# Sparse attention of a two-block transformer: the stage in which eight heads attend to selected keys, reordered from single units to pairs of units

## The chip, the cores and the metric

The program runs on one core of a Trainium2 chip. The metric is the device time of one execution in microseconds (us). Engines are named as in the profile: PE is the matrix engine (PEld its weight loads), DVE the vector engine, ACT the scalar engine, POOL and SP issue the DMAs.

## The reference

A first block (gated convolution, dilated attention) is followed by a second block; the change lies in the second block's sparse attention. 512 tokens, 8 query heads of 64, 2 key/value heads. An index score picks 128 keys for each query, and attention runs over these:

```python
score = jnp.where(allowed[None], score, -jnp.inf)
top_s, top_i = lax.top_k(score, k_sel)
...
s = jnp.einsum('bqgrd,bqkgd->bqgrk', q_blk, kg).astype(jnp.float32) * att_scale
p = jax.nn.softmax(s, axis=-1).astype(vg.dtype)
return jnp.einsum('bqgrk,bqkgd->bqgrd', p, vg)
```

Beside it stand an mLSTM branch and gated projections: `ga` and `gb` are gate projections of the normed input N, `pb` is the projection of the mLSTM output, which is multiplied by sigmoid(gb), and `pa` that of the attention output.

## The kernel before

All work is float32. A dense product (a "tile", 128 output rows by 512 tokens) is made of 24 matmuls on a high and a low part of weights and inputs (`tile`, line 1731). Its weights come through a ring of four slots: SP loads `w_raw`, ACT writes `w_hi` and `w_lo` (`prep`), POOL issues a DMA that finishes `w_lo`. ACT prepares three tiles ahead.

The stage in question is stage 10. Its 32 units are (query block b of 128, chunk c, half): `SPARSE_UNITS` runs over b first, so units 0 to 7 have b = 0 and one key block of 128, units 24 to 31 have b = 3 and four. Instead of gathering keys, the kernel adds a bias of -1e30 to every key that was not picked. A unit u goes through:

- scores on PE, both units of a pair together (`two_scores`, line 2201, on the two row halves), into bank 4 + u % 2;
- `masked(u)` on DVE (line 1523): adds the bias, takes the row maximum into `ds_P`, signals `m_done`;
- `exps(u)` on ACT (line 905), signals `e_done`;
- `normalise(u)` on DVE (lines 1532, 1533), signals `p_done`;
- transposes on PE (line 2285) into bank 6 + u % 2, signal `t_done`;
- a copy to `ds_PT` on ACT (line 547), signals `pt_done`;
- the value products on PE (line 2301), 64 columns of values by 128 queries for each key block, signal `o_done`.

Between the units PE computes 16 dense tiles, listed in `FILL`: gb 0 to 7 at units 0 to 7, ga 4 to 7 at units 8, 10, 12, 14, and pb 0 to 3 at units 17, 20, 24, 28. They use banks 0 and 1. A gb or ga tile takes one bank and is copied out by ACT; its `fill` waits only until the tile two before it has been read. A pb tile takes both banks, so `fill` waits until every tile before it has been read (`read_out`); DVE multiplies it out of the banks in `gate` (line 1648). `out_hi` (ACT) and `out_lo` (DVE) take the finished attention output of one query block out of its bank. DVE also does the last rounds of the top-128 search (`top_eight`, `UNIT_ROUNDS`) in this stage, and ACT turns the eight gb tiles into sigmoids at `SIGMOIDS_AT`. Every engine runs its own program in the order in which it is written; only semaphores hold it back.

Of the kernel before, what the change touches and what calls it, by code (L numbers as in the profile page):

```python
# [19 lines left out]
P = 128  # L20
# [69 lines left out]
class Counts:  # L90
# [18 lines left out]
    def repeat(self, eng, times, rates):  # L109
# [9 lines left out]
        for s, r in made.items():  # L119
# [18 lines left out]
MIX_TILES = (("v", 3), ("kv", 0), ("q", 0), ("o", 0), ("q", 1), ("q", 2), ("o", 1), ("q", 3), ("kv", 2), ("o", 2),  # L138
             ("o", 3), ("ga", 0), ("ga", 1), ("ga", 2), ("ga", 3))
TOP_ROUNDS = {**{s: 1 for s in range(-2, 6)}, **{s: 2 for s in range(6, 10)}}  # L140
UNIT_ROUNDS = {**{u: ((2, 1), (3, 1)) for u in range(6)}, 6: ((2, 1),), 7: ((2, 1),),
               **{u: ((3, 2),) for u in (8, 10, 12, 14)}, 17: ((3, 1),), 20: ((3, 1),)}
FILL = {**{u: ("gb", u) for u in range(8)}, **{8 + 2 * n: ("ga", 4 + n) for n in range(4)},
        17: ("pb", 0), 20: ("pb", 1), 24: ("pb", 2), 28: ("pb", 3)}
FILL_NO = {u: n for n, u in enumerate(FILL)}
SIGMOIDS_AT = 10
# [10 lines left out]
def build(nc, weights, x_in, ple_in, pos_in, params_in, consts_in, masks_in, out, spill):  # L157
    ctx = ExitStack()
    with ctx:
# [377 lines left out]
        def _(act):  # L537
# [8 lines left out]
            def copy(out_ap, in_ap):  # L546
                return act.activation(out_ap, in_ap, ACT.Copy)  # L547
# [468 lines left out]
            def out_hi(b):  # L1016

                copy(ya_hi[:, :, b * P:(b + 1) * P], ps[:, 2 + b % 2, :].rearrange("p (c q) -> p c q", q=P))\
                    .then_inc(split_hi, 1)
                k.up(split_hi)  # L1020

            for u in range(32):
                n = P * (SPARSE_UNITS[u][2] + 1)
                act.wait_ge(t_done, k.up(t_done))
                if u >= 2:
                    act.wait_ge(o_done, k.up(o_done))
                copy(ds_PT[:, u % 2, 0:n], ps[:, 6 + u % 2, 0:n]).then_inc(pt_done, 1)
                k.up(pt_done)
                if u < 30:
                    exps(u + 2)  # L1030
                if u in FILL:
                    prep()
                    k.up(tile_done)
                if u % 8 == 1 and u > 1:
                    act.wait_ge(o_done, k.at(o_done))
                    out_hi(u // 8 - 1)
                if u - 1 in FILL and FILL[u - 1][0] != "pb":
                    kind, n = FILL[u - 1]
                    act.wait_ge(tile_done, TILES0[10] + FILL_NO[u - 1] + 1)
                    copy(mb[:, n, :] if kind == "gb" else gate_a(n), ps[:, FILL_NO[u - 1] % 2, :]).then_inc(read_out, 1)  # L1040
                    k.up(read_out)
                if u == SIGMOIDS_AT:
# [39 lines left out]
        def _(dve):  # L1082
# [557 lines left out]

            begin(k, 10)

            def gate(u):

                m = FILL[u][1]
                dve.wait_ge(tile_done, TILES0[10] + FILL_NO[u] + 1)
# [8 lines left out]
            def out_lo(c):  # L1655
                dve.wait_ge(split_hi, k.up(split_hi))
                q = slice(c * P, (c + 1) * P)
                dve.tensor_tensor(ya_lo[:, :, q], ps[:, 2 + c % 2, :].rearrange("p (c q) -> p c q", q=P),
                                  ya_hi[:, :, q].bitcast(F32), ALU.subtract).then_inc(split_lo, 1)
                k.up(split_lo)  # L1660

            for u in range(32):
                if u < 31:
                    normalise(u + 1)
                if u < 30:
                    masked(u + 2)
# [12 lines left out]
            k.up(t_done, 2)
            k.up(o_done, 32)  # L1680
# [30 lines left out]
        def _(pe):  # L1711
# [550 lines left out]
            stage_end(pe, "pe", k, 9)  # L2262

            begin(k, 10)
            def fill(u):

                kind, n = FILL[u]
                if kind == "pb":
                    pe.wait_ge(read_out, k.at(read_out))
                    pe.wait_ge(split_lo, values)  # L2270
                    tile([(i, True, True, blocks(yb_hi, yb_lo, n=4, first=4 * i)) for i in range(2)])
                else:
                    pe.wait_ge(read_out, k.at(read_out, -1))
                    tile([(FILL_NO[u] % 2, True, True, blocks(N_hi, N_lo))])
                k.up(read_out)

            values = k.n[split_lo]

            pe.wait_ge(var_done, k.at(var_done))
            for u in range(33):  # L2280
                if u < 32:
                    b = SPARSE_UNITS[u][2]
                    pe.wait_ge(p_done, k.up(p_done))
                    for kb in range(b + 1):
                        mm = pe.transpose(ps[:, 6 + u % 2, kb * P:(kb + 1) * P],
                                          ds_P[:, u % 2, kb * P:(kb + 1) * P], ident)
                    mm.then_inc(t_done, 1)
                    k.up(t_done)
                if u < 30 and u % 2 == 0:
                    two_scores(u + 2)  # L2290
                if u in FILL:
                    fill(u)
                if u:

                    c, half, b = SPARSE_UNITS[u - 1]
                    rows = slice(HEAD * half, HEAD * half + HEAD)
                    pe.wait_ge(pt_done, k.up(pt_done))
                    if u % 8 == 1 and b >= 2:
                        pe.wait_ge(split_lo, values + b - 1)
                    for kb in range(b + 1):  # L2300
# [203 lines left out]
```

## Time and profile before

| | |
|---|---|
| median of 3 runs | 1865.81 us (1860.45, 1865.81, 1866.29) |
| profiled execution, own time | 1860.73 us |
| its span | 1858.7 us (2.0 us lie around it) |
| mean granted clock of PE | 0.994 of full speed |
| busy share PE, PEld, ACT, DVE, POOL | 97%, 76%, 61%, 48%, 17% |
| chain that ended last, share PE, DVE, ACT | 78%, 15%, 4% |

PE is on the chain for most of the span, so the time is read from what PE does and from what it waits for. The busy share of PE counts overlapping matmuls, so costs are better taken from start to start of neighbouring groups.

### The profile page before, as it was taken

How to read it: one execution, taken by the hardware profiler on the slowest of the kernel's cores; microseconds unless marked ns; L12 is line 12 of the kernel's file. 1: busy time of each engine (PE TensorE's matmuls, PEld its weight loads, DVE VectorE, ACT ScalarE, POOL GpSimd, SP SyncE). 2: the span in 40 equal slices, each digit the busy share in tenths (PEclk: the TensorE clock that was granted, in tenths of full speed). 3: DMA queues.
4: the chain of work that ended last, by engine and by line, in shares of the span. 5: the costliest groups of instructions: out<-in, count | busy, mean ns of one | idle time of the engine just before them, and what ended most of it. 6: DMA issues, size and time to landing. Idle time of an engine off the chain costs nothing.

```text
span 1858.7 us, 24263 instructions
## 1 busy us (share of the span) xinstructions
PE 1803.4 (97%) x8915; PEld 1419.5 (76%) x8915; DVE 900.8 (48%) x1588; ACT 1132.2 (61%) x1548; POOL 315.4 (17%) x409
## 2 busy tenths in 40 slices
PE   6999899999999889999999999999999999999999
PEld 4877687777777678888888876767766888888887
DVE  5999557656657564222211165696464432222100
ACT  6687858666656476555554475666565565556443
POOL 1222012322222011111111111011100111111111
PEclk9999999999999999999999999999999999999999
DMA  8899688865565277888889976446743888888897
GB/s 237 192 211 203 170 202 198 195 155 133 139 142 135 87 170 188 199 191 193 197 203 230 228 179 158 114 113 138 162 121 91 210 189 196 197 192 197 200 215 191
DMA packets 94039, 328.05 MB, mean 176 GB/s; under 512 B 12416, under 2 KB 12544, under 8 KB 93184
## 3 DMA queue, kind: packets, MB, share of 16 engines
q0 software_dynamic: 47440, 158.36, 46.5%
q1 hardware_dynamic: 43920, 157.57, 25.8%
q10 hardware_dynamic: 2592, 10.94, 1.6%
q8 instruction: 57, 0.93, 0.2%
q14 instruction: 30, 0.25, 0.0%
HBM read 162.45 MB, written 6.29 MB: 91 GB/s over the span
## 4 chain that ended last, share of the span: by engine, by line
PE 78%; DVE 15%; ACT 4%; issue 2%; DMA 1%; ACTq 0%; DVEq 0%
PE ps L1731 67%; DVE cv_acc L1293 3%; DVE tmp L1293 3%; PE ps L1748 2%; PE ps L1806 1%; DMA w_lo<-w_raw 1%; PE ps L2240 1%; DVE rs L1108 1%; DVE rs L1109 1%; PE ps L2025 1%; DVE rs L1107 1%; ACT at_Sm L837 1%; DVE at_Sm L1396 1%; PE ps L1767 1%; PE ps L2013 0%
## 5 line engine op out<-in xcount | busy, mean ns | idle before, releaser
L1731 PE MATMUL ps<-H_hi,w_hi 128*128 128x512 f32 x1272 | 510.0, 401 | 8.5 <-DMA w_lo<-w_raw 6.3
L1731 PE MATMUL ps<-H_hi,w_lo 128*128 128x512 f32 x1272 | 496.1, 390 | 0.0
L1731 PE MATMUL ps<-H_lo,w_hi 128*128 128x512 f32 x1272 | 495.7, 390 | 0.0
L482 POOL DMA_DIRECT2D w_lo<-w_raw x289 | 250.0, 865 | 1352.6 <-ACT w_lo L561 1319.4
L547 ACT ACTIVATE w_hi<-w_raw 128x1024 fp32r<-128x1024 f32 x292 | 306.3, 1049 | 121.7 <-PE ps L1731 120.7
L561 ACT ACTIVATE w_lo<-w_raw 128x1024 fp32r<-128x1024 f32 x292 | 304.6, 1043 | 0.0
L1731 PEld LDWEIGHTS ps<-H_hi,w_hi 128*128 128x128 f32 x1272 | 239.2, 188 | 68.9 <-issue 15.3
L1731 PEld LDWEIGHTS ps<-H_lo,w_hi 128*128 128x128 f32 x1272 | 239.3, 188 | 55.9 <-issue 7.2
L1731 PEld LDWEIGHTS ps<-H_hi,w_lo 128*128 128x128 f32 x1272 | 239.0, 188 | 50.3
L1147 DVE SCALAR_TENSOR_TENSOR X<-ps,X 128x512 f32<-128x512 f32 (+1 forms) x36 | 27.0, 751 | 252.9 <-PE ps L1731 245.3
L1731 PE MATMUL ps<-mid_hi,w_hi 128*128 128x512 f32 x352 | 136.9, 389 | 0.0
L1731 PE MATMUL ps<-mid_lo,w_hi 128*128 128x512 f32 x352 | 136.9, 389 | 0.0
L1731 PE MATMUL ps<-mid_hi,w_lo 128*128 128x512 f32 x352 | 136.9, 389 | 0.0
L1228 DVE TENSOR_TENSOR tmp<-ps,rx 128x512 f32<-128x512 f32 x44 | 30.4, 692 | 201.2 <-PE ps L1731 201.2
L1731 PE MATMUL ps<-N_hi,w_hi 128*128 128x512 f32 x280 | 116.6, 416 | 0.0
L547 ACT ACTIVATE mid_hi<-tmp 128x512 f32 x44 | 27.8, 631 | 145.8 <-DVE tmp L1232 145.8
L1731 PE MATMUL ps<-N_hi,w_lo 128*128 128x512 f32 x280 | 109.3, 390 | 0.0
L1731 PE MATMUL ps<-N_lo,w_hi 128*128 128x512 f32 x280 | 109.3, 390 | 0.0
L1731 PEld LDWEIGHTS ps<-mid_hi,w_hi 128*128 128x128 f32 x352 | 66.1, 188 | 13.8
L1731 PEld LDWEIGHTS ps<-mid_hi,w_lo 128*128 128x128 f32 x352 | 66.1, 188 | 13.7
L1223 DVE TENSOR_TENSOR sq<-ps,rx 128x512 f32<-128x512 f32 x44 | 30.4, 692 | 95.1 <-PE ps L1731 94.6
L1731 PEld LDWEIGHTS ps<-mid_lo,w_hi 128*128 128x128 f32 x352 | 66.1, 188 | 13.6
(367 smaller groups left out, 2751.9 us busy)
## 6 DMA issues: line engine op xcount, KB each, us to landing
w_raw<-weights SPq DMA_DIRECT2D x292, 512.0 KB, 4.6
w_lo<-w_raw POOLq DMA_DIRECT2D x289, 512.0 KB, 5.4
cv_yl<-cv_a POOLq DMA_DIRECT2D x8, 256.0 KB, 3.3
pl_P<-spill ACTq DMA_DIRECT2D x1, 2048.0 KB, 8.5
spill<-X ACTq DMA_DIRECT2D x8, 256.0 KB, 5.2
X<-spill ACTq DMA_DIRECT2D x2, 1024.0 KB, 6.6
out<-X SPq DMA_DIRECT2D x8, 256.0 KB, 4.9
at_C<-cv_Y POOLq DMA_DIRECT2D x7, 256.0 KB, 8.6
```

What stands on the lines that cost most here:

```text
L482: pool.dma_start(w_lo[:, u, :], w_raw[:, u, :], accum_op=ALU.add).then_inc(lo_landed[u], 16)
L547: return act.activation(out_ap, in_ap, ACT.Copy)
L561: act.activation(w_lo[:, s, :].bitcast(F32R), w_raw[:, s, :], ACT.Copy, scale=-1.0).then_inc(hi_done, 1)
L837: act.activation(probs, probs, ACT.Exp, bias=st[:, 1:2], accum_out=st[:, 2:3])\
L1107: link(dve.tensor_tensor(to[:, :], r0[:, :], r0[:, :], ALU.mult))
L1108: link(dve.scalar_tensor_tensor(to[:, :], to[:, :], -0.5, var[:, :], ALU.mult, ALU.mult))
L1147: dve.scalar_tensor_tensor(X[:, m:m + n, :], src, scale, X[:, m:m + n, :], ALU.mult, ALU.add)\
L1223: dve.tensor_tensor(sq[:, j, :], ps[:, bank_of(k.n["prep"] - AHEAD - 1), :], rx[:, :], ALU.mult).then_inc(scaled, 1)
L1228: dve.tensor_tensor(tmp[:, j, :], ps[:, bank_of(k.n["prep"] - AHEAD - 1), :], rx[:, :], ALU.mult).then_inc(read_out, 1)
L1293: dve.scalar_tensor_tensor(acc, a[:, 0:S - t], w, acc, ALU.mult, ALU.add).then_inc(dve_chain, 1)
L1731: mm = pe.matmul(ps[:, bank, :], w, x, start=first and n == 0 and q == 0, stop=last and n == len(blocks) - 1 and q == 2, skip_group_check= ...
L1748: mm = pe.matmul(ps[:, banks[which], :], w, x[:, b, :], start=b == 0 and q == 0, stop=b == KC - 1 and q == 2, skip_group_check=True)
```

## The change

Stage 10 runs over 16 steps of two units instead of over units. PE makes the transposes of both units, the scores of the next two, one dense tile, and then the value products of both units, alternating between the two heads, which write the lower and the upper 64 partitions of the same bank. `FILL` is re-spaced to one tile a step: gb at steps 0 to 7, ga at 8 to 11, pb at 12 to 15. The top-128 rounds are re-spaced too (their number stays), the sigmoids stand at step 9, and ACT and DVE work in the order of pairs.

```diff
-UNIT_ROUNDS = {**{u: ((2, 1), (3, 1)) for u in range(6)}, 6: ((2, 1),), 7: ((2, 1),),
-               **{u: ((3, 2),) for u in (8, 10, 12, 14)}, 17: ((3, 1),), 20: ((3, 1),)}
-FILL = {**{u: ("gb", u) for u in range(8)}, **{8 + 2 * n: ("ga", 4 + n) for n in range(4)},
-        17: ("pb", 0), 20: ("pb", 1), 24: ("pb", 2), 28: ("pb", 3)}
+PAIR_ROUNDS = {**{n: ((2, 2), (3, 1)) for n in range(4)}, **{n: ((3, 2),) for n in range(4, 10)}}
+FILL = {**{n: ("gb", n) for n in range(8)}, **{8 + n: ("ga", 4 + n) for n in range(4)},
+        **{12 + n: ("pb", n) for n in range(4)}}
...
@@ ACT
-            for u in range(32):
-                n = P * (SPARSE_UNITS[u][2] + 1)
-                act.wait_ge(t_done, k.up(t_done))
-                if u >= 2:
-                    act.wait_ge(o_done, k.up(o_done))
-                copy(ds_PT[:, u % 2, 0:n], ps[:, 6 + u % 2, 0:n]).then_inc(pt_done, 1)
-                k.up(pt_done)
-                if u < 30:
-                    exps(u + 2)
-                if u in FILL:
-                    prep()
-                    k.up(tile_done)
-                if u % 8 == 1 and u > 1:
-                    act.wait_ge(o_done, k.at(o_done))
-                    out_hi(u // 8 - 1)
-                if u - 1 in FILL and FILL[u - 1][0] != "pb":
+            for step in range(SPARSE_PAIRS):
+                if step:
+                    act.wait_ge(o_done, k.up(o_done, 2))
+                for u in (2 * step, 2 * step + 1):
+                    n = P * (SPARSE_UNITS[u][2] + 1)
+                    act.wait_ge(t_done, k.up(t_done))
+                    copy(ds_PT[:, u % 2, 0:n], ps[:, 6 + u % 2, 0:n]).then_inc(pt_done, 1)
+                    k.up(pt_done)
+                if step + 1 < SPARSE_PAIRS:
+                    exps(2 * step + 2)
+                    exps(2 * step + 3)
+                prep()
+                k.up(tile_done)
+                if step % 4 == 0 and step:
+                    out_hi(step // 4 - 1)
+                if step and FILL[step - 1][0] != "pb":
+                    kind, n = FILL[step - 1]
+                    act.wait_ge(tile_done, TILES0[10] + FILL_NO[step - 1] + 1)
+                    copy(mb[:, n, :] if kind == "gb" else gate_a(n), ps[:, FILL_NO[step - 1] % 2, :])\
+                        .then_inc(read_out, 1)
...
@@ DVE
-            for u in range(32):
-                if u < 31:
-                    normalise(u + 1)
-                if u < 30:
-                    masked(u + 2)
-                if u in FILL:
-                    prep()
-                if u % 8 == 1 and u > 1:
-                    out_lo(u // 8 - 1)
-                if u - 1 in FILL and FILL[u - 1][0] == "pb":
-                    gate(u - 1)
+            normalise(1)
+            for step in range(SPARSE_PAIRS):
+                first = 2 * step + 2
+                if step + 1 < SPARSE_PAIRS:
+                    masked(first)
+                    masked(first + 1)
+                prep()
+                if step + 1 < SPARSE_PAIRS:
+                    normalise(first)
+                    normalise(first + 1)
+                if step % 4 == 0 and step:
+                    out_lo(step // 4 - 1)
+                if step and FILL[step - 1][0] == "pb":
+                    gate(step - 1)
...
+            gate(SPARSE_PAIRS - 1)
             out_lo(3)
...
@@ PE
-            for u in range(33):
-                if u < 32:
-                    b = SPARSE_UNITS[u][2]
+            for step in range(SPARSE_PAIRS):
+                both = [(u, *SPARSE_UNITS[u]) for u in (2 * step, 2 * step + 1)]
+                for u, _, _, b in both:
                     pe.wait_ge(p_done, k.up(p_done))
...
-                if u < 30 and u % 2 == 0:
-                    two_scores(u + 2)
-                if u in FILL:
-                    fill(u)
-                if u:
-
-                    c, half, b = SPARSE_UNITS[u - 1]
-                    rows = slice(HEAD * half, HEAD * half + HEAD)
-                    pe.wait_ge(pt_done, k.up(pt_done))
...
+                if step + 1 < SPARSE_PAIRS:
+                    two_scores(2 * step + 2)
+                fill(step)
+                pe.wait_ge(pt_done, k.up(pt_done, 2))
...
+                for kb in range(b + 1):
+                    for u, c, half, _ in both:
+                        rows = slice(HEAD * half, HEAD * half + HEAD)
                         mm = pe.matmul(ps[rows, 2 + b % 2, c * P:(c + 1) * P],
...
-                                       ds_PT[:, (u - 1) % 2, kb * P:(kb + 1) * P], start=kb == 0, stop=kb == b)
+                                       ds_PT[:, u % 2, kb * P:(kb + 1) * P], start=kb == 0, stop=kb == b,
+                                       skip_group_check=True)
```

The order of instructions shows three places. First PE at the start of stage 10, before (L2285 a transpose, L2201 scores, L1731 a dense tile's matmuls):

```order
L2285 MATMUL ps<-con,ds_P 128x128 [waits p_done,var_done]
L2201 MATMUL ps<-ds_kvi,X 128x128 [waits m_done]
L2201 MATMUL ps<-ds_kvi,X 128x128
L1731 MATMUL ps<-N_hi,w_hi 128x512 [waits lo_landed1,read_out]
L1731 MATMUL ps<-N_lo,w_hi 128x512
```

The same place of the changed kernel, whose lines have moved by five:

```order
L2290 MATMUL ps<-con,ds_P 128x128 [waits p_done,var_done]
L2290 MATMUL ps<-con,ds_P 128x128 [waits p_done]
L2206 MATMUL ps<-ds_kvi,X 128x128 [waits m_done]
L2206 MATMUL ps<-ds_kvi,X 128x128
L1736 MATMUL ps<-N_hi,w_hi 128x512 [waits lo_landed1,read_out]
```

The transpose of unit 1, which stood behind the first dense tile, now stands ahead of it, with its wait for `p_done`.

Second, ACT where the last ga tile is copied out (`ga_late<-ps`), before: this copy is the last `ga_late` row here, at unit 15, and PE's first pb tile comes at unit 17.

```order
L547 ACTIVATE ds_PT<-ps 128x256 [waits o_done,t_done]
L905 ACTIVATE ds_P,ds_st<-ds_P,ds_st 128x384 [waits m_done]
L547 ACTIVATE ga_late<-ps 128x512 [waits tile_done]
L547 ACTIVATE ds_PT<-ps 128x384 [waits o_done,t_done]
L905 ACTIVATE ds_P,ds_st<-ds_P,ds_st 128x384 [waits m_done]
```

And in the changed kernel, where it is the last row of step 12, whose pb tile needs it:

```order
L547 ACTIVATE ds_PT<-ps 128x512 [waits t_done,o_done]
L547 ACTIVATE ds_PT<-ps 128x512 [waits t_done]
L905 ACTIVATE ds_P,ds_st<-ds_P,ds_st 128x512 [waits m_done] x2
L547 ACTIVATE w_hi<-w_raw 128x1024 [waits tile_done,landed0]
L561 ACTIVATE w_lo<-w_raw 128x1024
L547 ACTIVATE ya_hi<-ps 128x4x128
L547 ACTIVATE ga_late<-ps 128x512 [waits tile_done]
```

Ahead of the copy now stand both exponentials, a weight preparation and the read-out of a query block.

Third, DVE in step 13 of the changed kernel: two `masked` (the ISA rows), two `normalise`, then `gate` (the row `mb<-mb,ps`), which frees the banks for the pb tile of the same step.

```order
L1524 ISA ds_P,ds_st<-ps,ds_acc 128x512 [waits s_done,t_done]
L1524 ISA ds_st 128x1
L1527 TENSOR_SCALAR ds_st<-ds_st 128x1 [waits dve_chain]
L1533 RECIPROCAL ds_st<-ds_st 128x1 [waits e_done]
L1534 TENSOR_SCALAR ds_P<-ds_P,ds_st 128x512 [waits dve_chain]
L1533 RECIPROCAL ds_st<-ds_st 128x1 [waits e_done]
L1534 TENSOR_SCALAR ds_P<-ds_P,ds_st 128x512 [waits dve_chain]
L1649 TENSOR_TENSOR mb<-mb,ps 128x1024 [waits gated,tile_done]
```

Before, `gate` stood behind one `normalise` and one `masked`, one unit after its tile, and the next pb tile came three or four units after the last.

## Rows read from the trace of the kernel before

**Rows 1.** Waits of PE from 1283 to 1436 us: total, times, longest
```profile
PE ps L2285 <- DVE ds_P L1533: 4.0, 5, 1.1
```

**Rows 2.** Timeline of PE, units of one key block: start, duration
```profile
1286.75 0.27 PE L2285 MATMUL ps<-con,ds_P 128*128 128x128 f32 x1
...
1298.62 0.43 PE L2301 MATMUL ps<-ds_PT,ds_kvi 128*64 128x128 f32 x2
1298.99 0.33 PE L2285 MATMUL ps<-con,ds_P 128*128 128x128 f32 x1
1299.25 0.49 PE L2201 MATMUL ps<-ds_kvi,X 64*128 64x128 f32 x4
1299.67 0.50 PE L1731 MATMUL ps<-N_hi,w_hi 128*128 128x512 f32 x1
```

**Rows 3.** Timeline of PE, units of four key blocks
```profile
1414.93 1.13 PE L2201 MATMUL ps<-ds_kvi,X 64*128 64x512 f32 x4
1415.98 0.50 PE L1731 MATMUL ps<-yb_hi,w_hi 128*128 128x512 f32 x1
...
1421.69 1.09 PE L2301 MATMUL ps<-ds_PT,ds_kvi 128*64 128x128 f32 x8
1422.71 0.66 PE L2285 MATMUL ps<-con,ds_P 128*128 128x128 f32 x4
1423.30 1.09 PE L2301 MATMUL ps<-ds_PT,ds_kvi 128*64 128x128 f32 x8
...
1426.67 1.84 PE L2301 MATMUL ps<-ds_PT,ds_kvi 128*64 128x128 f32 x16
```

**Rows 4.** Timeline of PE, value products of the dilated attention (stage 4)
```profile
635.44 1.09 PE L2013 MATMUL ps<-at_PT,at_V 128*64 128x128 f32 x24
636.47 0.50 PE L2042 MATMUL ps<-at_Yh,w_hi 128*128 128x512 f32 x1
```

**Rows 5.** Timeline of DVE, end of `normalise(1)`
```profile
1289.67 0.29 DVE L1533 TENSOR_SCALAR ds_P<-ds_P,ds_st 128x128 f32<-128x128 f32 x1
```

**Rows 6.** Timeline of DVE and ACT, the chain of a unit
```profile
1408.69 0.58 ACT L547 ACTIVATE ya_hi<-ps 128x512 fp32r<-128x512 f32 x1
...
1415.75 0.16 DVE L1532 RECIPROCAL ds_st<-ds_st 128x1 f32<-128x1 f32 x1 [0.88 <-ACT ds_P L905]
1416.35 0.68 DVE L1523 CUSTOM_DVE_ANT_0 ds_P<-ps,ds_acc 128x512 f32<-128x512 f32 x1
1417.27 0.72 ACT L905 ACTIVATE ds_P<-ds_P,ds_st 128x512 f32<-128x512 f32 x1 [1.06 <-DVE ds_st L1526]
1417.99 1.04 ACT L547 ACTIVATE w_hi<-w_raw 128x1024 fp32r<-128x1024 f32 x1
1418.11 0.16 DVE L1532 RECIPROCAL ds_st<-ds_st 128x1 f32<-128x1 f32 x1 [0.88 <-ACT ds_P L905]
1418.94 1.04 ACT L561 ACTIVATE w_lo<-w_raw 128x1024 fp32r<-128x1024 f32 x1
...
1423.40 0.69 DVE L1523 CUSTOM_DVE_ANT_0 ds_P<-ps,ds_acc 128x512 f32<-128x512 f32 x1 [4.60 <-PE ps L2285]
1424.22 1.22 DVE L1648 TENSOR_TENSOR mb<-mb,ps 128x1024 f32<-128x1024 f32 x1
```

**Rows 7.** Timeline of PE behind two longer gaps: in brackets the idle time
```profile
175.72 0.47 PE L1731 MATMUL ps<-cv_yh,w_hi 128*128 128x512 f32 x1 [2.53 <-issue]
229.87 0.77 PE L1731 MATMUL ps<-H_hi,w_hi 128*128 128x512 f32 x1 [3.35 <-DMA w_lo<-w_raw]
```

**Rows 8.** Stretches: length, busy of PE, PEld, DVE, ACT, POOL; granted clock, DMA share, GB/s
```profile
229.90:232.60 2.70, 2.70 (x7) 2.12 (x8) 0.18 (x1) 2.70 (x4) 0.85 (x1) 0.50 1.04 199
20.80:24.40 3.60, 3.60 (x9) 2.83 (x10) 3.53 (x6) 2.92 (x5) 0.86 (x1) 0.50 0.87 170
```

**Rows 9.** Timeline of ACT, the sigmoids: table load to the next copy
```profile
1351.21 1.28 ACT L1045 ACT_TABLE_LOAD   x1
...
1357.72 0.39 ACT L547 ACTIVATE ds_PT<-ps 128x256 f32<-128x256 f32 x1
```

More of the change, by code:

```diff
@@ L140 @@
 TOP_ROUNDS = {**{s: 1 for s in range(-2, 6)}, **{s: 2 for s in range(6, 10)}}
-UNIT_ROUNDS = {**{u: ((2, 1), (3, 1)) for u in range(6)}, 6: ((2, 1),), 7: ((2, 1),),
-               **{u: ((3, 2),) for u in (8, 10, 12, 14)}, 17: ((3, 1),), 20: ((3, 1),)}
-FILL = {**{u: ("gb", u) for u in range(8)}, **{8 + 2 * n: ("ga", 4 + n) for n in range(4)},
-        17: ("pb", 0), 20: ("pb", 1), 24: ("pb", 2), 28: ("pb", 3)}
-FILL_NO = {u: n for n, u in enumerate(FILL)}
-SIGMOIDS_AT = 10
+PAIR_ROUNDS = {**{n: ((2, 2), (3, 1)) for n in range(4)}, **{n: ((3, 2),) for n in range(4, 10)}}
+FILL = {**{n: ("gb", n) for n in range(8)}, **{8 + n: ("ga", 4 + n) for n in range(4)},
+        **{12 + n: ("pb", n) for n in range(4)}}
+FILL_NO = {step: n for n, step in enumerate(FILL)}
+SIGMOIDS_AT = 9
+SPARSE_PAIRS = 16
 RAW_TILES = 3
@@ L1020, in out_hi @@
                 k.up(split_hi)
-            for u in range(32):
-                n = P * (SPARSE_UNITS[u][2] + 1)
-                act.wait_ge(t_done, k.up(t_done))
-                if u >= 2:
-                    act.wait_ge(o_done, k.up(o_done))
-                copy(ds_PT[:, u % 2, 0:n], ps[:, 6 + u % 2, 0:n]).then_inc(pt_done, 1)
-                k.up(pt_done)
-                if u < 30:
-                    exps(u + 2)
-                if u in FILL:
-                    prep()
-                    k.up(tile_done)
-                if u % 8 == 1 and u > 1:
-                    act.wait_ge(o_done, k.at(o_done))
-                    out_hi(u // 8 - 1)
-                if u - 1 in FILL and FILL[u - 1][0] != "pb":
-                    kind, n = FILL[u - 1]
-                    act.wait_ge(tile_done, TILES0[10] + FILL_NO[u - 1] + 1)
-                    copy(mb[:, n, :] if kind == "gb" else gate_a(n), ps[:, FILL_NO[u - 1] % 2, :]).then_inc(read_out, 1)
+            for step in range(SPARSE_PAIRS):
[18 more added lines that the diff above has]
+                        .then_inc(read_out, 1)
                     k.up(read_out)
-                if u == SIGMOIDS_AT:
+                if step == SIGMOIDS_AT:
                     act.wait_ge(read_out, k.at(read_out))
@@ L1641, in _, with gate @@
             begin(k, 10)
-            def gate(u):
-                m = FILL[u][1]
-                dve.wait_ge(tile_done, TILES0[10] + FILL_NO[u] + 1)
+            def gate(step):
+                m = FILL[step][1]
+                dve.wait_ge(tile_done, TILES0[10] + FILL_NO[step] + 1)
                 dve.wait_ge(gated, sigmoids + m + 1)
@@ L1660, in out_lo @@
                 k.up(split_lo)
-            for u in range(32):
-                if u < 31:
-                    normalise(u + 1)
-                if u < 30:
-                    masked(u + 2)
-                if u in FILL:
-                    prep()
-                if u % 8 == 1 and u > 1:
-                    out_lo(u // 8 - 1)
-                if u - 1 in FILL and FILL[u - 1][0] == "pb":
-                    gate(u - 1)
-                for b, rounds in UNIT_ROUNDS.get(u, ()):
+            normalise(1)
[12 more added lines that the diff above has]
+                    gate(step - 1)
+                for b, rounds in PAIR_ROUNDS.get(step, ()):
                     for _ in range(rounds):
                         top_eight(allowed(b))
-                    if all(b != other for n in range(u + 1, 32) for other, _ in UNIT_ROUNDS.get(n, ())):
+                    if all(b != other for n in range(step + 1, SPARSE_PAIRS) for other, _ in PAIR_ROUNDS.get(n, ())):
                         to_bias(allowed(b))
+            gate(SPARSE_PAIRS - 1)
             out_lo(3)
@@ L2264, in _, with fill @@
             begin(k, 10)
-            def fill(u):
-                kind, n = FILL[u]
+            def fill(step):
+                kind, n = FILL[step]
                 if kind == "pb":
@@ L2273, in fill @@
                     pe.wait_ge(read_out, k.at(read_out, -1))
-                    tile([(FILL_NO[u] % 2, True, True, blocks(N_hi, N_lo))])
+                    tile([(FILL_NO[step] % 2, True, True, blocks(N_hi, N_lo))])
                 k.up(read_out)
@@ L2288, in _ @@
                     k.up(t_done)
-                if u < 30 and u % 2 == 0:
-                    two_scores(u + 2)
-                if u in FILL:
-                    fill(u)
-                if u:
-                    c, half, b = SPARSE_UNITS[u - 1]
-                    rows = slice(HEAD * half, HEAD * half + HEAD)
-                    pe.wait_ge(pt_done, k.up(pt_done))
-                    if u % 8 == 1 and b >= 2:
-                        pe.wait_ge(split_lo, values + b - 1)
-                    for kb in range(b + 1):
+                if step + 1 < SPARSE_PAIRS:
+                    two_scores(2 * step + 2)
+                fill(step)
+                pe.wait_ge(pt_done, k.up(pt_done, 2))
+                if step % 4 == 0 and b >= 2:
+                    pe.wait_ge(split_lo, values + b - 1)
+                for kb in range(b + 1):
+                    for u, c, half, _ in both:
+                        rows = slice(HEAD * half, HEAD * half + HEAD)
                         mm = pe.matmul(ps[rows, 2 + b % 2, c * P:(c + 1) * P],
                                        ds_kvi[:, 2, kb * P + rows.start:kb * P + rows.stop],
-                                       ds_PT[:, (u - 1) % 2, kb * P:(kb + 1) * P], start=kb == 0, stop=kb == b)
-                    mm.then_inc(o_done, 1)
-                    k.up(o_done)
+                                       ds_PT[:, u % 2, kb * P:(kb + 1) * P], start=kb == 0, stop=kb == b,
+                                       skip_group_check=True)
+                        if kb == b:
+                            mm.then_inc(o_done, 1)
+                            k.up(o_done)
             k.up(m_done, 2)
```

## The prediction

> **What bounds the kernel now.** I read the page first: PE is busy for 97% of the span and holds 78% of the chain that ended last. Then the waits of PE in the stretch of stage 10, where the change lies: 4.0 us in five waits, all of them transposes waiting for `normalise` [rows 1]. Then PE's timeline, which the sum needs. The stretch runs from the first transpose at 1286.75 to the end of the last value products, 1426.67 + 1.84 = 1428.51 [rows 2, 3], so 141.8 us, of which PE waits 4.0. It is bound by PE's own work, and a change pays if it takes work from PE without adding waits.
>
> From start to start of neighbouring groups that work has simple prices. Value products: 0.37 for one key block (1298.62 to 1298.99), 1.02 for four (1421.69 to 1422.71), which is 0.15 for the group and 0.215 a block. Transposes: 0.26 and 0.59, so 0.15 and 0.11 a block. Scores of a pair: 0.42 and 1.05, so 0.21 and 0.21 a block [rows 2, 3]. Before, there are 32 value groups with 80 blocks (22.0 us), 32 transpose groups with 80 blocks (13.6), and 15 pairs of scores with 39 blocks (11.3), together 46.9. What is left of the 141.8 is 90.9 for the 16 dense tiles, 5.68 each; the row shows 5.71 (1415.98 to 1421.69) [rows 3]. The bookkeeping closes.
>
> **The change, part by part.**
>
> *Value products in pairs.* Two heads alternate on the two column halves. The trace of before has no such products in this stage, but has the pattern in stage 4 (line 2013): 24 matmuls that cover 480 query columns for each of two heads take 635.44 to 636.47, 1.03 us [rows 4]. By the price of single heads, 960 columns would take 0.15 + 7.5 x 0.215 = 1.76. Less the 0.15, the pair takes 0.88 for 3.75 blocks, 0.235 a block of both heads. So 16 groups and 40 pair blocks: 2.4 + 9.4 = 11.8, against 22.0: **-10.2**. Bounds: perfect overlap, 0.215, gives 11.0; none gives 2.4 + 17.2 = 19.6. I take 11.8, since the pattern is the same.
>
> On this overlap a page speaks against the change: the Trainium skill, TensorE: Matmul & The Clock Gate, section Part 3 (packing small matmuls), says that weight loads overlap running matmuls only where the row group differs, and here both heads use all rows. By it the value products would cost up to the 19.6 above. The trace disagrees: 24 loads and matmuls in 0.88 us.
>
> *Transposes in pairs.* The blocks stay, 16 groups fall away: 16 x 0.15, **-2.4**.
>
> *Waits for `normalise`.* Before, a unit without a tile in front of its transposes waits for DVE, 4.0 in all. Now every pair has a tile of 5.7 between its scores and its transposes, while the P of the second unit is ready about 0.1 + 0.82 + 0.92 + 0.84 + 0.7 = 3.4 after the scores (the pieces are below). This cover hides it: **-4.0**. The top-128 rounds on DVE come behind both `normalise` and have what is left of the step, as have the sigmoids on ACT: 1351.21 to 1357.72, 6.5 us [rows 9]. At step 9 ACT has 2 copies, 2 exponentials, preparation and a tile copy (0.96 + 1.44 + 1.9 + 0.48) ahead of them, in a step of PE of 8.2. By the four-block durations the P of unit 23 is ready some 0.2 before its transpose, and b = 2 is shorter; so nothing, but with little left, and each us that ACT loses more costs one.
>
> *The start.* The transpose of unit 1 moves ahead of scores and tile. `normalise(1)` has not moved, it stands behind the end of the mLSTM's work on DVE and ends at 1289.67 + 0.29 = 1289.96 [rows 5]. PE would be there at 1286.75 + 0.11 = 1286.86. **+3.1**, with scores, tile and everything of PE queued behind it. Before, a tile covered this.
>
> *The read-outs ahead of the pb tiles.* A pb tile needs both banks, so it waits for every earlier tile's read-out. Gb and ga tiles wait only for the one before last, so for them one step's delay is harmless. With Z as the moment at which PE would begin the tile, right behind the scores:
>
> - Hand-over from PE to DVE: 0.10 (1423.30 to 1423.40). Second `masked` starts 0.82 later (1423.40 to 1424.22). From a `masked` to its exponential 0.92 (1416.35 to 1417.27); exponential 0.72 (1417.27 to 1417.99); from its start to the reciprocal 0.84 (1418.11); a `normalise` 0.60 (1415.75 to 1416.35); preparation 2 x 0.95 = 1.90 (1417.99 to 1418.94); a copy of a bank 0.58, with the next one 0.48 behind [rows 3, 6].
> - Step 12: the last ga tile is copied out by ACT behind both exponentials, the preparation and `out_hi`: 0.10 + 0.82 + 0.92 + 0.72 + 1.90 + 0.48 + 0.58 = 5.5, with the signal 5.6. **+5.6**.
> - Steps 13 and 14: the banks are freed by `gate`, behind two `masked` and two `normalise`: 0.10 + 0.82 + 0.92 + 0.84 + 0.60 + 1.22 = 4.5, with the signal 4.6, twice. **+9.2**.
> - Step 15 has no scores; `gate` needs 1.3 behind tile 14, and value products and transposes of 1.1 and 1.0 cover it. The last `gate`, 1.2, lies beside the last value products and `out_hi`, so the end of the stage stays.
>
> Behind the waiting tile stand the value products of its pair and the next transposes; their inputs are ready, so no second wait follows, and the three stalls cannot overlap, as each begins from the scores of its own step.
>
> *The clock.* Behind an idle gap of 3.35 us the granted clock is 0.50, the 1.2 GHz level, for 2.7 us of work; behind the long gap at the start of the span it is 0.50 for 3.6; behind a gap of 2.53 the first matmul takes 0.47 against 0.77, so it stayed at 2.4 GHz [rows 7, 8]. Half of 2.7 and of 3.6 is 1.35 and 1.8 lost. Three gaps of 4.6 to 5.6 at 1.6: **+4.8**. The 3.1 at the start lies between the rows: 0 or 1.6, and I take 0.
>
> Sum: -10.2 - 2.4 - 4.0 + 3.1 + 5.6 + 9.2 + 4.8 = **+6.1 us**. The copies, exponentials, tiles and DMAs are as many as before; weight preparation still runs three tiles ahead at over 6.8 us a tile, so the DMA is covered. Against the profiled execution's own 1860.7 this gives 1866.8; against the median of the runs shown, 1865.8, it gives 1871.9. I take 1870, between the two.
>
> **The rivals.**
>
> 1. *Stalls without the clock.* The gaps come as computed but PE keeps the full clock: +6.1 - 4.8 = +1.3, some 1862 to 1867. For it: 2.53 us idle left the clock alone. Against it: 3.35 did not.
> 2. *The read-outs come in time* (the other side). Before, `gate` and the last ga copy always lay ahead of the next pb tile. If ACT and DVE reached them within a tile's margin now, the 14.8 and the 4.8 fall away: -13.5, about 1850. For it: ACT is busy for 61% only. Against it: the order of instructions puts the copy behind exponentials that cannot begin before the scores. It decides where stalls and clock together stay under 13.5.
> 3. *The column halves don't overlap* (the page named above would have it so): value products 19.6 in place of 11.8, +13.9, about 1878. Against it: rows 4.
> 4. *More is late than I see*: ACT behind the sigmoids, or a lowered clock at the start, 1 to 3 us more: 1871 to 1873.
> 5. *It evens out*: the stalls are 1 us shorter each because ACT or DVE runs ahead, and the net is within 3 us of zero, 1861 to 1868.
>
> **How the numbers follow.** The bound for telling a change from none is 0.3%, 5.6 us. My forecast, with rival 4 as its upper part, holds 0.62; since 6.1 lies just above the bound, three quarters of this (0.46) counts as slower and 0.16 as the same. Rival 1 has 0.12 (same), rival 5 0.10 (same), rival 3 0.06 (slower), rival 2 0.10 (faster). So slower 0.52, same 0.38, faster 0.10. The range leaves out rivals 2 and 3 and reaches over rivals 1, 4 and 5: 1860.7 + 0.5 at the low end, 1865.8 + 6.1 + 1.6 + 3 at the high end, 1861 to 1877.
>
> **What the changed profile would show.** PE: a gap of 3.1 us ahead of the second transpose, released by DVE; gaps of 5.6, 4.6 and 4.6 ahead of the first matmul of the pb tiles 0 to 2, released by ACT's `ga_late` copy and by `gate`; none ahead of pb 3. Value groups of 16 matmuls in 1.1 us at b = 3. Granted clock 0.50 for some 3 us behind each long gap. The whole from first transpose to last value product: 147.9 us instead of 141.8. It is wrong if the gaps ahead of the pb tiles are absent or short, if the clock holds 1.00 through them, or if a group of 16 takes 1.9.

## The result and the profile after

| | before | changed |
|---|---|---|
| median of 12 runs each | 1865.86 us (1859.25 to 1866.72) | 1871.73 us (1868.58 to 1874.81) |
| ratio, 95% interval | | 1.0042 (1.0028 to 1.0056) |
| profiled execution, span | 1858.7 us, clock 0.994 | 1872.4 us, clock 0.985 |

The changed kernel is slower by about 0.4% (5.9 us between the medians, 7.8 by the ratio). The waits of PE from 1283 to 1445 us, after (us in total, times, longest), answer to [rows 1]:

```profile
PE ps L1736 <- DVE mb L1649: 9.3, 2, 4.6
PE ps L1736 <- ACT ga_late L547: 5.6, 1, 5.6
PE ps L2290 <- DVE ds_P L1534: 3.0, 1, 3.0
```

Five short waits of 4.0 us together have become four long ones of 17.9. The timeline of PE, after, shows where they stand (start, duration; in brackets the idle time before); it answers to [rows 2, 3]. L2290 is a transpose, L2206 scores, L1736 a dense tile's first matmul, L2303 the value products:

```profile
1292.65 0.27 PE L2290 MATMUL ps<-con,ds_P 128*128 128x128 f32 x1
1295.90 0.33 PE L2290 MATMUL ps<-con,ds_P 128*128 128x128 f32 x1 [2.98 <-DVE ds_P L1534]
1296.16 0.71 PE L2206 MATMUL ps<-ds_kvi,X 64*128 64x128 f32 x4
1296.80 0.79 PE L1736 MATMUL ps<-N_hi,w_hi 128*128 128x512 f32 x1
...
1303.83 0.44 PE L2303 MATMUL ps<-ds_PT,ds_kvi 128*64 128x128 f32 x4
1304.20 0.44 PE L2290 MATMUL ps<-con,ds_P 128*128 128x128 f32 x2
...
1304.99 0.50 PE L1736 MATMUL ps<-N_hi,w_hi 128*128 128x512 f32 x1
...
1310.67 0.44 PE L2303 MATMUL ps<-ds_PT,ds_kvi 128*64 128x128 f32 x4
...
1395.65 0.80 PE L1736 MATMUL ps<-yb_hi,w_hi 128*128 128x512 f32 x1 [5.64 <-ACT ga_late L547]
...
1402.74 1.09 PE L2303 MATMUL ps<-ds_PT,ds_kvi 128*64 128x128 f32 x16
1403.76 1.09 PE L2290 MATMUL ps<-con,ds_P 128*128 128x128 f32 x8
1404.78 1.13 PE L2206 MATMUL ps<-ds_kvi,X 64*128 64x512 f32 x4
...
1410.54 0.80 PE L1736 MATMUL ps<-yb_hi,w_hi 128*128 128x512 f32 x1 [4.63 <-DVE mb L1649]
...
1418.66 1.09 PE L2303 MATMUL ps<-ds_PT,ds_kvi 128*64 128x128 f32 x16
...
1426.47 0.80 PE L1736 MATMUL ps<-yb_hi,w_hi 128*128 128x512 f32 x1 [4.63 <-DVE mb L1649]
...
1433.52 1.09 PE L2303 MATMUL ps<-ds_PT,ds_kvi 128*64 128x128 f32 x16
...
1441.06 1.09 PE L2303 MATMUL ps<-ds_PT,ds_kvi 128*64 128x128 f32 x16
```

Three things are to be seen. A value group of a pair takes 0.37 at one block (1303.83 to 1304.20) and 1.02 at four (1402.74 to 1403.76), the time of one head before. The gaps stand ahead of the second transpose and of the pb tiles 0 to 2; there is none ahead of pb 3. And behind each gap the tile is long: 7.03, 7.09, 8.12 and 7.05 us from its first matmul to the value products, against 5.68 (1304.99 to 1310.67) where there was no gap. The windows of the same trace tell why (length; busy of PE, PEld, DVE, ACT, POOL; granted clock, DMA share, GB/s):

```profile
1286.00:1292.00 6.00, 6.00 (x28) 4.39 (x27) 3.45 (x12) 4.27 (x9) 0.85 (x1) 1.00 0.95 229
177.00:180.00 3.00, 2.93 (x7) 2.38 (x8) 3.00 (x6) 2.66 (x4) 1.79 (x3) 0.50 1.02 198
1395.60:1398.60 3.00, 2.95 (x7) 2.37 (x8) 0.24 (x1) 0.00 (x0) 0.19 (x1) 0.50 0.83 167
1410.50:1413.50 3.00, 2.96 (x7) 2.38 (x8) 0.00 (x0) 0.04 (x1) 0.86 (x1) 0.50 0.44 89
1296.80:1299.60 2.80, 2.80 (x9) 2.22 (x8) 2.32 (x13) 2.08 (x6) 0.00 (x0) 0.50 0.36 142
320.20:323.20 3.00, 3.00 (x7) 1.64 (x6) 2.75 (x8) 2.57 (x4) 0.86 (x1) 0.50 0.99 320
```

Behind the gaps the granted clock is 0.50, the 1.2 GHz level; 1286 to 1292, where PE had been busy, has 1.00. The rows at 177 and 320 lie ahead of the stretch and are taken up below. The timeline of DVE and ACT in step 13, after, answers to [rows 6] and gives the length of the gap that ends at 1410.54:

```profile
1406.05 0.69 DVE L1524 CUSTOM_DVE_ANT_0 ds_P<-ps,ds_acc 128x512 f32<-128x512 f32 x1 [10.22 <-PE ps L2206]
...
1406.91 0.69 DVE L1524 CUSTOM_DVE_ANT_0 ds_P<-ps,ds_acc 128x512 f32<-128x512 f32 x1
...
1407.83 0.72 ACT L905 ACTIVATE ds_P<-ds_P,ds_st 128x512 f32<-128x512 f32 x1
...
1408.67 0.16 DVE L1533 RECIPROCAL ds_st<-ds_st 128x1 f32<-128x1 f32 x1 [0.17 <-ACT ds_P L905]
...
1409.28 1.21 DVE L1649 TENSOR_TENSOR mb<-mb,ps 128x1024 f32<-128x1024 f32 x1
```

The gate's data has been in the banks since 1402.7, and DVE has stood idle for 10.22 us when its first `masked` begins. The gate starts at 1409.28 only because it is written behind two `masked`, which wait for scores, and two `normalise`, which wait for exponentials.

From the first transpose to the end of the last value products the stretch takes 1292.65 to 1442.15, **149.5 us against 141.8**: 7.7 more. The spans of the two profiled executions differ by 13.7; another 5.9 lie ahead of the stretch, which begins at 1292.65 instead of 1286.75, in work that the change doesn't touch. Timeline of PE, after, behind three gaps there; the first two answer to [rows 7]:

```profile
177.07 0.77 PE L1736 MATMUL ps<-cv_yh,w_hi 128*128 128x512 f32 x1 [2.58 <-issue]
...
232.46 0.77 PE L1736 MATMUL ps<-H_hi,w_hi 128*128 128x512 f32 x1 [3.20 <-DMA w_lo<-w_raw]
...
318.92 0.50 PE L1736 MATMUL ps<-H_hi,w_hi 128*128 128x512 f32 x1 [1.69 <-DVE H_lo L1142]
```

The gaps are about as long as before, but behind the first some 7 matmuls follow one another at 0.43 us instead of 0.23 (none before), and behind the second 12 or 13 instead of 6. Behind the third the clock falls about 1 us later (320.20 in the windows above), where the same matmuls of the kernel before have 1.00. Together the three make up some 3.5 of the 5.9; 1.35 were already there at the end of the first gap (177.07 against 175.72). The spread of the totals fits this: both kernels' times fall into two groups some 5 us apart (before, 1859 to 1862 and about 1866; changed, 1868.6 to 1870 at a mean clock of 0.989, and 1873.5 to 1874.8 at 0.985), and since the profile before is of the shorter group and the one after of the longer, a small difference is best read from the stretch.

### The profile page after: what moved, and what is told of

The parts are those of the page before. It is cut to its first block, busy times and chain, and to the rows that moved or that the text cites. A ratio compares the mean times of both kernels' runs of the same rounds, so it can differ in the third digit from the quotient of the medians.

```text
span 1872.4 us, 24234 instructions
## 1 busy us (share of the span) xinstructions
PE 1804.0 (96%) x8915; PEld 1420.6 (76%) x8915; DVE 902.9 (48%) x1588; ACT 1131.8 (60%) x1548; POOL 314.9 (17%) x409
## 4 chain that ended last, share of the span: by engine, by line
PE 79%; DVE 14%; ACT 3%; issue 2%; DMA 1%; ACTq 0%; DVEq 0%
PE ps L1736 68%; DVE cv_acc L1294 3%; DVE tmp L1294 3%; PE ps L1753 2%; PE ps L1811 1%; DMA w_lo<-w_raw 1%; PE ps L2245 1%; DVE rs L1110 1%; DVE rs L1109 1%; PE ps L2206 1%; PE ps L2030 1%; PE ps L2290 1%; DVE rs L1108 1%; ACT at_Sm L837 1%; PE ps L2303 1%
## 5 line engine op out<-in xcount | busy, mean ns | idle before, releaser
L1736 PE MATMUL ps<-H_hi,w_hi 128*128 128x512 f32 x1272 | 511.1, 402 | 8.2 <-DMA w_lo<-w_raw 6.1
L1736 PE MATMUL ps<-H_hi,w_lo 128*128 128x512 f32 x1272 | 496.7, 391 | 0.0
L1736 PE MATMUL ps<-H_lo,w_hi 128*128 128x512 f32 x1272 | 496.7, 390 | 0.0
L1736 PEld LDWEIGHTS ps<-H_hi,w_hi 128*128 128x128 f32 x1272 | 239.8, 188 | 69.0 <-issue 15.5
L1736 PEld LDWEIGHTS ps<-H_lo,w_hi 128*128 128x128 f32 x1272 | 239.9, 189 | 55.6 <-issue 7.1
L1736 PEld LDWEIGHTS ps<-H_hi,w_lo 128*128 128x128 f32 x1272 | 239.6, 188 | 50.8
L1736 PE MATMUL ps<-mid_hi,w_hi 128*128 128x512 f32 x352 | 136.9, 389 | 0.0
L1736 PE MATMUL ps<-mid_lo,w_hi 128*128 128x512 f32 x352 | 136.9, 389 | 0.0
L1736 PE MATMUL ps<-mid_hi,w_lo 128*128 128x512 f32 x352 | 136.9, 389 | 0.0
L1736 PE MATMUL ps<-N_hi,w_hi 128*128 128x512 f32 x280 | 117.3, 419 | 0.0
L1736 PE MATMUL ps<-N_hi,w_lo 128*128 128x512 f32 x280 | 109.9, 392 | 0.0
L1736 PE MATMUL ps<-N_lo,w_hi 128*128 128x512 f32 x280 | 109.7, 392 | 0.0
L1736 PEld LDWEIGHTS ps<-mid_hi,w_lo 128*128 128x128 f32 x352 | 66.1, 188 | 13.7
L1736 PEld LDWEIGHTS ps<-mid_lo,w_hi 128*128 128x128 f32 x352 | 66.1, 188 | 13.7
L1736 PEld LDWEIGHTS ps<-mid_hi,w_hi 128*128 128x128 f32 x352 | 66.1, 188 | 13.7
```

Of the source, the lines that this page charges most:

```text
L1736: mm = pe.matmul(ps[:, bank, :], w, x, start=first and n == 0 and q == 0, stop=last and n == len(blocks) - 1 and q == 2, skip_group_check= ...
```

## The experiments

All ratios are to the kernel before, with their 95% intervals; the changed kernel has 1.0042. "Stretch" is first transpose to end of last value products.

**e1_reads_first: both read-outs at the head of their step.** It tells whether the order on ACT and DVE makes the gaps.

```diff
@@ ACT
             for step in range(SPARSE_PAIRS):
+                if step and FILL[step - 1][0] != "pb":
+                    ...  # the copy of the gb or ga tile of step - 1, moved up
                 if step:
                     act.wait_ge(o_done, k.up(o_done, 2))
@@ DVE
                 first = 2 * step + 2
+                if step and FILL[step - 1][0] == "pb":
+                    gate(step - 1)
                 if step + 1 < SPARSE_PAIRS:
                     masked(first)
```

> Both read-outs stand first in their step: ACT copies the last gb or ga tile out ahead of the copies of the transposes, DVE runs gate ahead of masked. Theory (the pb tiles wait for read-outs that are queued behind the chain of the next pair): the gaps of 5.6, 4.6 and 4.6 us ahead of the first three pb tiles fall to nothing, and the time that these tiles lost at the lower clock (5.3 us in the changed kernel's profile) goes with them; the stretch from the first transpose to the last value product shrinks from 149.5 to about 129.5 us, the time from 1871.7 to about 1851.7, ratio to the kernel before 0.992 to 0.993. Rival (the gaps come from the pairs themselves, since PE runs ahead of ACT and DVE): the gaps move to the transposes or the value products, the time stays within 4 us of the changed kernel.

Measured: **0.9934 (0.9916 to 0.9953)**, median 1850.72. Of the waits of PE in the stretch the one of 3.0 at the start is left; the three ahead of the pb tiles are gone. The stretch takes 129.2 us, as expected. Same instructions, other places, 1.1% of the whole.

**e5_act_only and e6_dve_only: one of the two moves each.**

> Only ACT's copy of the last gb or ga tile is moved to the head of its step; gate on DVE stays behind both normalise. Theory (each stall belongs to its own read-out): the gap of 5.6 us ahead of pb 0 goes, with the 1.4 us that the tile behind it lost to the lowered clock; the gaps of 4.6 us ahead of pb 1 and pb 2 stay. 7.0 us less than the changed kernel, ratio to before 1.0004. Rival (the wait moves on to the next pb tile, as DVE is late from the same exponentials): the next gap grows and less than 3 us is gained.

> Only gate on DVE is moved to the head of its step; ACT's copies stay behind exponentials and preparation. Theory: the two gaps of 4.6 us go with 3.8 us of lowered clock behind them, the gap of 5.6 us ahead of pb 0 stays; 13.1 us less than the changed kernel, ratio to before 0.9972. With the run before it the two savings should add up to that of both together (20 us by the profile, 0.9934 measured against 1.0042).

Measured: **1.0004 (0.9989 to 1.0018)** and **0.9971 (0.9957 to 0.9984)**. Against 1.0042 the ACT half is worth 0.0038 (7.1 us), the DVE half 0.0071 (13.2 us), together 0.0109, and both at once 0.0108: within the intervals the two savings add up, so each stall belongs to its own read-out. By the changed kernel's rows they are 5.6 + 1.4 = 7.0 and 9.3 + 2.4 + 1.4 = 13.1.

**e2_norm_early: `normalise(1)` right behind `normalise(0)`**, ahead of the end of the mLSTM's work on DVE.

```diff
                     masked(1)
                     normalise(0)
+                    normalise(1)
...
-            normalise(1)
             for step in range(SPARSE_PAIRS):
```

> Only the normalise of unit 1 is moved, from behind the mLSTM's last work on DVE to right behind the normalise of unit 0. Theory: the gap of 3.0 us ahead of the second transpose goes, and with it the lowered clock over the first tile (1.6 us): 4.6 us less than the changed kernel, about 1867.1, ratio to before about 1.0007. Rival (PE would then wait for the first copies or scores instead, since ACT has a split of the mLSTM's output first): less than 1.5 us is gained. The DVE chain of the mLSTM is 0.4 us later, which nothing waits for before the first pb tile.

Measured: **1.0014 (1.0 to 1.0028)**. The gap at the start is gone, those of 5.64, 4.63 and 4.63 stay. 0.0028 less than the changed kernel is 5.2 us. The rows give 4.6, 3.0 of wait and 1.6 of lowered clock, and the intervals allow for the difference.

**e4_busy_gap: 18 matmuls in the idle time** ahead of pb 1 and 2, into a bank of which nothing reads the result. It leaves the wait for `gate` and takes away only the idleness.

```diff
+                if step in (13, 14):
+                    pe.wait_ge(split_lo, values + 3)
+                    for _ in range(18):
+                        pe.matmul(ps[:, 2, :], yb_hi[:, 0, 0:P], yb_hi[:, 0, :], start=True, stop=True)
                 fill(step)
```

> Adds 18 matmuls of 512 columns into a bank that is free, on data that is there, in front of the pb tiles of steps 13 and 14: they lie in the gaps of 4.63 us and need 4.1 us. Their results are not used. Theory (the price of a gap is the wait plus the lowered clock): the two waits stay, as the gate on DVE ends when it did, but the clock stays at full speed and the two tiles take 5.7 us instead of 8.1 and 7.1: 3.8 us less than the changed kernel, about 1867.9, ratio 1.0011. Rival (the slow matmuls have another cause, such as the transfers in flight): the tiles stay slow and the time stays, or grows by what the added matmuls overrun.

Measured: **1.0026 (1.0013 to 1.004)**, 3.0 us below the changed kernel. Timeline of PE of this kernel around steps 12 to 14:

```profile
1389.37 0.79 PE L1736 MATMUL ps<-yb_hi,w_hi 128*128 128x512 f32 x1 [5.64 <-ACT ga_late L547]
...
1399.72 4.40 PE L2299 MATMUL ps<-yb_hi 128*128 128x512 f32 x18
...
1404.42 0.50 PE L1736 MATMUL ps<-yb_hi,w_hi 128*128 128x512 f32 x1 [0.31 <-DVE mb L1649]
...
1410.09 1.09 PE L2307 MATMUL ps<-ds_PT,ds_kvi 128*64 128x128 f32 x16
```

The tile still starts 4.70 behind the place where it could (1399.72 to 1404.42), but then takes 5.67 to the value products (1404.42 to 1410.09) instead of 8.12. The tile of step 12, whose gap was left empty, still starts with a matmul of 0.79. The windows of this kernel show the clock, first behind a filled gap, then behind the empty one:

```profile
1404.50:1407.50 3.00, 3.00 (x13) 2.47 (x14) 0.00 (x0) 0.00 (x0) 0.86 (x1) 1.00 0.53 106
1389.40:1392.40 3.00, 3.00 (x7) 2.42 (x8) 0.15 (x1) 0.00 (x0) 0.11 (x1) 0.50 0.87 175
```

So the lowered clock is a cost of its own beside the wait, and in these gaps it came from PE standing idle. As a cure it is poor, since the wait remains.

**e3_serial: the two heads one after the other**, the pair's order kept.

```diff
-                for kb in range(b + 1):
-                    for u, c, half, _ in both:
+                for u, c, half, _ in both:
+                    for kb in range(b + 1):
```

> Only the order of the value products inside a pair is undone: all key blocks of one head, then all of the other, with everything else as in the changed kernel. Theory (the column halves overlap only where they alternate): a group of 16 matmuls at four key blocks takes 1.9 us instead of 1.02, 40 pair blocks at 0.43 instead of 0.22, so 8.4 us more, 1880, ratio 1.0087. Rival (two heads in a row overlap anyway, or the stalls of the pb tiles swallow it): within 2 us of the changed kernel. It also tells whether the gap ahead of the pb tiles depends on PE's own work: it should stay 5.6, 4.6, 4.6.

Measured: **1.0062 (1.0042 to 1.0082)**, only 0.002 (3.7 us) over the changed kernel, whose interval it overlaps, where 8.4 us were expected: this expectation missed. The timeline of PE of this kernel at three and at four blocks:

```profile
1356.28 1.14 PE L2303 MATMUL ps<-ds_PT,ds_kvi 128*64 128x128 f32 x12
1357.36 0.87 PE L2290 MATMUL ps<-con,ds_P 128*128 128x128 f32 x6
...
1397.81 1.58 PE L2303 MATMUL ps<-ds_PT,ds_kvi 128*64 128x128 f32 x16
1399.32 1.09 PE L2290 MATMUL ps<-con,ds_P 128*128 128x128 f32 x8
```

Groups of one to four blocks take 0.37, 0.59, 1.08 and 1.51, where alternating gives 0.37, 0.58, 0.81 and 1.02 and no overlap would give 1.87 at four. So alternating the heads is worth 4 x (0.01 + 0.27 + 0.49) = 3.1 us, and part of the second head's products overlap the first's even without it. The stretch of e3_serial is 155.2 us, 5.7 over the changed kernel. The other 2.6 lie at the four gaps, which are as long as they were, but behind which the slow work lasted longer in this execution (tiles of 7.3, 8.0 and 8.3 us ahead of the value products instead of 7.1, 8.1 and 7.05, and 1.4 more at the start).

**e7_all: e1 and e2 together**, the changed kernel without any of the four stalls. **e9_all_tail** adds to it a reordered end: the last value products between the halves of the last pb tile, `out_lo` ahead of the last gate.

> All three together: both read-outs at the head of their step, and the normalise of unit 1 ahead of the mLSTM's last work. Theory: PE has no wait left in stage 10 but the 1.5 us at its end, and the clock stays at full speed through it; 4.6 us less than with the read-outs alone, ratio 0.991, about 1849. Rival (what the start gives is lost elsewhere, as the sigmoids of step 9 leave only 0.2 to 1 us): a gap at the transposes of step 10, gain under 3 us.

> As the run before, and in the last step the value products stand between the two halves of the last pb tile, with out_lo ahead of the last gate on DVE. Theory: the read-out of the last query block (1.5 us, for which PE waited at the end of the stage before and after the change) lies beside the tile's second half of 2.7 us and goes: 1.5 us less, ratio 0.990. Rival (the copies of the last transposes, which then have only the tile's first half of 2.7 us, come late): a wait at the value products takes its place.

Measured: **0.9906 (0.9886 to 0.9927)**, median 1846.37, and **0.9899 (0.988 to 0.9919)**, 1845.16. In e7_all the only wait of PE left there is the one that the kernel before has too, at the stage's end (rows of the waits and the timeline of PE, e7_all):

```profile
PE ps L1736 <- issue: 1.5, 1, 1.5
```

```profile
1284.72 0.38 PE L2290 MATMUL ps<-con,ds_P 128*128 128x128 f32 x2
...
1382.90 1.09 PE L2303 MATMUL ps<-ds_PT,ds_kvi 128*64 128x128 f32 x16
1383.92 1.09 PE L2290 MATMUL ps<-con,ds_P 128*128 128x128 f32 x8
1384.94 1.13 PE L2206 MATMUL ps<-ds_kvi,X 64*128 64x512 f32 x4
1386.00 0.50 PE L1736 MATMUL ps<-yb_hi,w_hi 128*128 128x512 f32 x1
...
1408.02 1.09 PE L2303 MATMUL ps<-ds_PT,ds_kvi 128*64 128x128 f32 x16
```

The stretch takes 1284.72 to 1409.11, 124.4 us: 17.4 less than before and 25.1 less than in the changed kernel. The pb tiles start right behind the scores. In e9_all_tail PE waits nowhere in the stage, so the wait of 1.5 is gone, but its interval overlaps that of e7_all, and a gain of the whole is not shown. Both beat the kernel before and the changed one.

**Without the stalls, what makes the overlap?** Three kernels from e7_all. **e8_all_serial** takes e3's loop. **e10_by_twos** lets each head make two blocks in turn. **e11_same_half** writes both heads to the lower 64 partitions, so that one head's output is left out and the other's is mixed.

```diff
@@ e11_same_half
                     for u, c, half, _ in both:
-                        rows = slice(HEAD * half, HEAD * half + HEAD)
+                        rows = slice(0, HEAD)
```

> As e7_all, but with the value products of one head behind the other's, as in e3_serial. There the groups took 0.37, 0.58, 1.08 and 1.51 us against 0.37, 0.58, 0.81 and 1.02. Theory (PE takes the second head's products beside the first head's last ones, so some of the overlap comes by itself): 4 x (0.27 + 0.49) = 3.0 us more than e7_all, ratio to before 0.9922. Rival (my price before the change: no overlap without alternating): 8.4 us more, 0.9951.

> As e7_all, but the heads alternate after two key blocks (four matmuls) and not after each. Theory (four matmuls in a row are overlapped by what follows, as the pair of two key blocks in e3_serial was): groups as in e7_all, 0.58, 0.81 and 1.02 us. Rival (any run of one head costs): at four blocks 1.2 us or more.

> As e7_all in order and number of matmuls, but both heads use the value columns and output partitions of half 0, so the outputs of half 1 are left out and those of half 0 are mixed. Theory (the gain comes from the two column halves working at once, not from the matmuls standing together): a group of 16 takes 0.15 + 8 x 0.215 = 1.87 us instead of 1.02, groups at one to three blocks 0.58, 1.01, 1.44, all 40 pair blocks together 8.6 us more. Rival (PE overlaps any two matmuls with their weight loads once they alternate): 1.0 to 1.2 us.

Measured: e8_all_serial **0.9915 (0.99 to 0.993)**; e10_by_twos 1848.95 and e11_same_half 1851.55 us in one profiled run each. By the totals they can hardly be told apart, by the stretch and by the groups they can. The stretch takes 127.3 us in e8_all_serial (1287.00 to 1414.32), 124.6 in e10_by_twos (1292.18 to 1416.77) and 132.9 in e11_same_half (1286.41 to 1419.29), so 2.9, 0.2 and 8.5 more than the 124.4 of e7_all; 3.0, none and 8.6 had been expected. Timelines of PE at four blocks, first e8_all_serial, then e10_by_twos (L2304 are its value products), then e11_same_half:

```profile
1395.44 1.58 PE L2303 MATMUL ps<-ds_PT,ds_kvi 128*64 128x128 f32 x16
1396.95 1.09 PE L2290 MATMUL ps<-con,ds_P 128*128 128x128 f32 x8
```

```profile
1399.22 1.15 PE L2304 MATMUL ps<-ds_PT,ds_kvi 128*64 128x128 f32 x16
1400.29 1.09 PE L2290 MATMUL ps<-con,ds_P 128*128 128x128 f32 x8
```

```profile
1399.27 1.96 PE L2303 MATMUL ps<-ds_PT,ds_kvi 128*64 128x128 f32 x16
1401.16 1.09 PE L2290 MATMUL ps<-con,ds_P 128*128 128x128 f32 x8
```

The same 16 matmuls take 1.02 alternating on two halves, 1.07 by twos, 1.51 one head after the other, and 1.89 alternating on the same half. With one half the groups of one to four blocks are 0.58, 1.02, 1.46 and 1.89, near 0.15 + 0.215 for every block of every head (1.87 at four): no overlap at all. So the overlap comes from the two column halves, and alternation only has to be fine enough. The weight loads are no hindrance: those of a pair's group run beside its matmuls. Timeline of PEld, changed kernel:

```profile
1418.66 0.85 PEld L2303 LDWEIGHTS ps<-ds_PT,ds_kvi 128*64 128x64 f32 x16 [0.35 <-issue]
```

## Why the prediction was right, and where it was off

The forecast, 1870.0 with slower as the likeliest sign, stands against 1871.73. That the median lies so near is in part luck, since the totals of one kernel scatter by 6 to 7.5 us (first table); the stretch is the better judge. Step by step:

- **Value products, -10.2.** Measured 4 x (0.37 + 0.58 + 0.81 + 1.02) = 11.1 in place of 11.8, so -10.9. The pair block costs 0.215, the lower bound of the step; 0.235 from stage 4 [rows 4] was 9% high. The Trainium skill, TensorE: Matmul & The Clock Gate, section Part 3 (packing small matmuls), has weight loads overlap running matmuls only where the row group differs. Both heads use all rows, and the trace disagrees: the 16 weight loads of a pair's group run beside its 16 matmuls, which start at 1418.66 as well (the last row of the experiments). That rule speaks of weight loads alone; that the two halves would not overlap was the prediction's own step from it. Rival 3 falls by 1.02 on two column halves against 1.89 on one (e11_same_half).
- **Transposes, -2.4, and waits for `normalise`, -4.0.** Both hold: two heads' transposes take 1.02 at four blocks (1403.76 to 1404.78), against 2 x 0.59, and no transpose behind the first pair waits. The sigmoids at step 9 caused no wait of PE.
- **The start, +3.1.** 2.98, and e2_norm_early removes it.
- **The read-outs, +5.6 and +9.2.** 5.64 and 2 x 4.63, from durations and the order of instructions alone. e1, e5 and e6 show the cause; rival 2 (read-outs in time) is what e1_reads_first makes by hand. Rival 5 (each stall 1 us shorter) falls with the same rows.
- **The clock, +4.8 for three gaps, 0 for the start.** The size was off. The three tiles took 1.4, 2.45 and 1.4 too long, 5.3 in all, and the start 1.6 more (scores 0.64 instead of 0.42, tile 7.03 instead of 5.68). This is the step that missed: the working took 0 for the start, though its own rows left 0 or 1.6 open, because the gap of 2.53 in [rows 7] left the clock alone. All six kernels of this study that have that gap of 3.0 show the lowered clock behind it, as rival 4 had it, and even the 2.5 us gap near 176 us lowers it in four of the profiled executions (changed kernel, e2_norm_early, e6_dve_only, e10_by_twos), so one row of one execution was too little to read a limit from. Rival 1 (no clock cost) is excluded by the windows and by e4_busy_gap.

Sum of the terms, with -2.4 and -4.0 as forecast and the others as measured: -10.9 - 2.4 - 4.0 + 3.0 + 5.6 + 9.3 + 6.9 = +7.5, against +7.7 read from the stretch and +7.8 by the ratio. The forecast of 147.9 for the stretch was 1.6 short, which is the start's clock; that the smaller misses (-0.7 on the value products, +0.5 on the three gaps' clock) nearly cancel is luck.

What stays open: what decides, from one execution to the next, how long the clock stays down behind the same gap.

## What to carry to other kernels

Pairing did what it can do on PE: without its stalls it is 0.9% faster than the kernel before; with them, 0.4% slower. When steps are merged on engines that run in order, ask for each shared bank who reads it out, and put that read-out at the head of the step, ahead of anything that waits for this step's own PE work. And price a gap of PE as the wait plus the slow work behind it: here 17.9 us of waits cost another 6.9.

## What the runs showed of the hardware

- Two products on the two column halves overlap wholly, with a weight load for each: 16 matmuls of two heads in 1.02 us, as long as 8 of one head, against 1.89 on one half. Blocks by twos overlap nearly as well (1.07); with a head's four blocks in a row part of the overlap is left (1.51).
- The same gap can cost different amounts: 2.53 to 2.58 us idle near 176 us was followed by none or some 7 slow matmuls, 3.2 to 3.4 us near 231 by 6 to 7 or by 12 to 13 (by 12 to 13 in the same four executions in which the first gap was followed by 7), a gap of 1.69 us near 319 by some slow matmuls in the changed kernel and none in the kernel before, and the two gaps of 4.63 in one execution by 2.45 and 1.4 us of loss.
- 18 matmuls whose result nobody reads kept the granted clock at 1.00 through a wait of 4.7 us: the next tile took 5.67 us instead of 8.12.
